# Moving two projection tiles behind the expert lists and taking slot releases out of the router's matmuls

### What does this kernel compute?

```python
def _hier_moe(hn, w_rg, b_rg, w_re, b_re, w_gate, w_up, w_down):
    t = hn.reshape(-1, D_MODEL)
    pg = softmax(t @ w_rg + b_rg)
    pg_top, g_idx = top_k(pg, 1)
    le = (t @ w_re + b_re).reshape(n_tok, N_EXPERT_GROUPS, EXPERTS_PER_GROUP)
    pe = softmax(take_along_axis(le, g_idx[:, :, None], axis=1)[:, 0])
    pe_top, e_idx = top_k(pe, 2)
    w = pg_top * pe_top / sum(pe_top)
    gates = ...                      # w at the two chosen experts, else 0
    a = silu(t @ w_gate[e]) * (t @ w_up[e]) * gates
    return sum_e a @ w_down[e]

def _ple(h, p_i, g, w_proj, w_gate):
    return sigmoid(_rmsnorm(h, g) @ w_gate) * (p_i @ w_proj)

for i in range(2):
    h += mixer_i(_rmsnorm(h, g_mix[i]))
    h += _hier_moe(_rmsnorm(h, g_ffn[i]), ...)
    h += _ple(h, p[i], g_ple[i], ple_w_proj[i], ple_w_gate[i])
```

### Which lines change?

The router's matmuls no longer count used slots on `slot_free`; the next place that counts does so. Projection tile 6 moves behind the first expert list, tile 7 and the drain that counts the projection's slot behind the second list. In their former place stands one matmul of 128x512 constants (`keep_busy(0, 1)`), whose result nobody reads.

```diff
@@ logits(L, k)
             if k == KD - 1:
                 last.then_inc(sem("lg_ps"), 1)
-            else:
-                free_with(last)
@@ moe(L)
             last.then_inc(sem("rank_ps"), 1)
-            project(6, KD)
-            pe.drain().then_inc(sem("slot_free"), 1)
+            keep_busy(0, 1)
 
             pe.wait_ge(sem("sel_tv"), 4 * L + 4)
             list_pair(1, None)
+            project(6, 7)
             list_pair(2, 1)
+            project(7, KD)
+            pe.drain().then_inc(sem("slot_free"), 1)
             pe.wait_ge(sem("prj"), 8 * L + KD)
```

### Where does the old version spend its time?

How to read it: one execution, slowest core, us unless ns; L and a number is a source line. 1 busy time by engine, 2 the same in 40 slices (tenths; PEclk the granted TensorE clock), 3 DMA queues, 4 the chain that set the end, 5 groups by cost and what they waited for, 6 DMA issues and landing times.

```text
span 1129.5 us, 13594 instructions
## 1 busy us (share of the span) xinstructions
PE 1030.0 (91%) x5164; PEld 641.0 (57%) x5164; DVE 368.3 (33%) x941; ACT 191.2 (17%) x393; POOL 124.5 (11%) x170
## 2 busy tenths in 40 slices
PE   7999996999998788999999999999969999788793
PEld 5767664444433335777777777777634444333372
DVE  4555224222222013632236444221422222121154
ACT  2123123111111012221112010001301112111121
POOL 2443001111111101000000000000011111110101
PEclk9999998899999999999999999999969999998996
DMA  9956948699999978933334322343659999999511
GB/s 359 363 153 213 415 184 326 237 420 421 422 420 423 421 319 308 379 112 126 136 112 149 104 99 99 112 144 139 250 208 418 421 420 419 423 421 409 210 83 42
DMA packets 61475, 305.99 MB, mean 271 GB/s; under 512 B 13762, under 2 KB 21154, under 8 KB 29538
## 3 DMA queue, kind: packets, MB, share of 16 engines
q1 hardware_dynamic: 44064, 273.46, 60.5%
q0 software_dynamic: 14656, 25.72, 6.8%
q10 hardware_dynamic: 2690, 5.93, 1.4%
HBM read 308.10 MB, written 21.08 MB: 291 GB/s over the span
## 4 chain that ended last, share of the span: by engine, by line
PE 62%; DMA 22%; issue 7%; POOLq 3%; POOL 2%; DVE 2%; ACT 1%; SPq 0%; ACTq 0%; DVEq 0%
PE ps L1682 17%; DMA ring_sb<-stream 13%; PE ps L1534 13%; PE ps L1730 8%; PE ps L1543 6%; DMA scr_sb<-stream 5%; PE ps L1615 3%; PE ps L1446 3%; DMA hn_rows<-scr_sb 2%; PE ps L1520 2%; POOLq L486 2%; PE ps L1488 2%; DMA scr_sb<-hn_rows,scr_sb 1%; POOL ring_sb L487 1%; PE ps L1631 1%
## 5 line engine op out<-in xcount | busy, mean ns | idle before, releaser
L1682 PE MATMUL ps<-hn_sb,ring_sb 128*128 128x288 f32 x768 | 194.9, 408 | 0.0
L1534 PE MATMUL ps<-ring_sb,scr_sb 128*64 128x512 f32 x704 | 167.8, 627 | 26.4 <-DMA ring_sb<-stream 26.4
L1682 PEld LDWEIGHTS ps<-hn_sb,ring_sb 128*128 128x128 f32 x768 | 142.6, 190 | 37.3 <-DVE hn_sb L749 0.3
L1534 PEld LDWEIGHTS ps<-ring_sb,scr_sb 128*64 128x64 f32 x704 | 54.8, 144 | 135.4 <-issue 135.4
L1050 DVE SCALAR_TENSOR_TENSOR scr_sb<-ps,scr_sb 128x256 f32<-128x256 f32 x32 | 15.5, 484 | 255.4 <-ACT scr_sb L643 255.4
L1730 PE MATMUL ps<-scr_sb,ring_sb 128*128 128x288 f32 x384 | 95.3, 407 | 0.0
L1543 PE MATMUL ps<-ring_sb,scr_sb 128*64 128x512 f32 x352 | 83.8, 609 | 1.1 <-ACT scr_sb L647 0.9
L1730 PEld LDWEIGHTS ps<-scr_sb,ring_sb 128*128 128x128 f32 x384 | 72.2, 190 | 19.4
L1534 PE MATMUL ps<-scr_sb 128*64 128x512 f32 x240 | 71.3, 593 | 0.8 <-DMA scr_sb<-stream 0.8
L1615 PE MATMUL ps<-scr_sb,ring_sb 128*128 128x288 f32 x256 | 64.3, 406 | 0.0
L1138 DVE TENSOR_TENSOR scr_sb<-ps,std_rstd_sb 128x288 f32<-128x288 f32 x48 | 21.8, 453 | 124.4 <-PE ps L1682 124.4
(11 more groups left out here) (276 smaller groups left out, 1225.2 us busy)
## 6 DMA issues: line engine op xcount, KB each, us to landing
ring_sb<-stream SPq DMA_DIRECT2D x188, 1024.0 KB, 16.3
scr_sb<-stream SPq DMA_DIRECT2D x50, 1024.0 KB, 27.3
hn_sb<-stream SPq DMA_DIRECT2D x10, 1024.0 KB, 27.4
ring_sb<-row_pages POOLq DMA_DIRECT2D x64, 128.0 KB, 5.1
scr_sb<-key_pages SPq DMA_DIRECT2D x24, 192.0 KB, 9.0
ring_sb<-key_pages SPq DMA_DIRECT2D x24, 192.0 KB, 5.9
scr_sb<-y_rows POOLq DMA_DIRECT2D x8, 512.0 KB, 5.6
hn_rows<-scr_sb ACTq DMA_DIRECT2D x4, 512.0 KB, 10.0
```

Source lines behind the costliest of these rows:

```text
L1534: last = mm(ps[64 * a:64 * a + 64, 2 + b, :], xT[:, k, 64 * a:64 * a + 64], slot(a + 2 * (k // 4))[:, (k % 4) * 512:(k % 4) * 512 + 512], ...
L1682: last = mm(bank((i + 1) % 4, T), ring(s, (i % 2) * D + k * P, P), hn_t[:, k, :], start=(k == 0), stop=(k == KD - 1))
```

### How fast was the old version?

| | |
|---|---|
| median of 3 runs | 1131.21 us (1130.92 to 1136.72) |
| profiled execution | 1131.21 us, span 1129.5 us |
| PE busy | 1030.0 us (91%) |
| DMA, mean over the span | 271 GB/s; about 420 GB/s where weights stream without a pause (page, part 2) |
| chain that ended last | PE 62%, DMA 22%, issue 7% |
| of it, `ring_sb<-stream` and `scr_sb<-stream` | 13% and 5% |

### What did the forecast say?

The weight stream was taken to set each layer's end; idle stream time moved ahead of the prefetch would lose about 1 us per layer, 2 in all. Forecast 1133.0 us, range 1129.0 to 1138.0.

### Faster or slower?

The kernel now needs 0.65% more time.

The changed kernel takes 1139.59 us (median of 8 runs, 1136.88 to 1140.97) against 1132.26 us of the kernel before in the same comparison: ratio 1.0065, 95% interval 1.0046 to 1.0086, slower by 7.3 us. It lies outside the predicted range of 1129 to 1138. The profiled execution took 1143.73 us (span 1142.1 us), 4.1 us above its median. Of the eleven further executions of the changed kernel, four took more than 1143 us too.

A forecast was written before the change was run, and what follows sets the result against it.

The forecast's parts named there:

- what bounds the stretch: Between router and first expert pair of each layer: the stream sets the layer's end; only stream time lost or won counts.
- some 7 us: TensorE's start after the gather: sooner by this much, freeing slots before the queue needs them, which wins nothing.
- The pause of the stream behind its prefetch: Idle transfer time from about 200 to 211.3 us moves ahead of the prefetch: about 1 us lost per layer.
- the store and the gather run nearly alone: Normalized rows' store (12.19 us) and gather (8.25 us), before beside weight loads, now run nearly alone.
- the order of the lists: Reordering the expert lists between router and gather wins nothing by itself, since the gather waited for the rows.
- when the drain comes: Behind second list (190.05 us) and a tile of 1 to 2 us: near 191 us, bytes near 192.
- strongest rival: Half clock for lists and projection, drain 3 us later in both layers: 1139 us; chance of slower 0.15.
- what lies behind the experts: After each layer's experts: no term given; the sum held only stream time, 2 us in all.

### Why the prediction of a small loss was wrong

**The main cause.** The expert stages end when the weight stream has delivered the last pair of experts, and the change held the stream back: in layer 0 the transfer engines moved 10.05 MB instead of 11.34 between 170 and 215 us, and the last pair's down products began 2.8 us later. Before, the router's matmuls (`logits`) counted the last 1 MB slot of the mixer's output projection as used, and five 1 MB loads left between 172 and 175 us. With that count gone the next one is the drain of the projection `p_i @ w_proj`, which the same change moved behind the second list of rows for the experts (`list_pair`); the loads left at 193 us. Where the new order stayed and only the count was put back, the time was 1132.1 us, that of the kernel before (ratio 0.9988, 0.9972 to 1.0004), against 1139.59 us of the changed kernel. Where only the count was taken out and the drain stayed ahead of the lists, so that the loads left at 186 us, it was 1126.15 us. Where the new order stayed and a matmul at 183 us did the counting, it was 1129.39 us. So it takes both parts of the change to lose: the count gone from the router, and the drain behind the lists.

**Right: what bounds the stretch.** The prediction held that in this stretch only stream time lost or won counts, and that a TensorE that starts sooner wins nothing. In layer 0 the first transposes of gathered rows came 6.8 us sooner (193.19 instead of 199.96 us; "some 7 us" was forecast), the last pair 2.8 us later. The pause of the stream behind its prefetch vanished, as forecast, and reappeared ahead of it.

**Right: the store and the gather run nearly alone.** The landing of the last part of the store of normalized rows, 128 KB, took 3.5 us instead of 12.2, and the first gather of these rows 3.3 us where it took 8.25 us before. The Trainium skill's page "DMA: Bandwidth & Descriptors", section "Issuing engines are not separate DMA queues", says that transfers started by ScalarE, SyncE and GpSimd run on the same 16 DMA engines and interleave. The trace agrees: 12.2 us beside five weight loads and 3.5 us without them, though ScalarE's queue issued the store in both.

**Right: the order of the lists.** It was said to win nothing by itself. With the new order and the count put back the time is the old one: ratio 0.9988, interval 0.9972 to 1.0004.

**Wrong: when the drain comes.** This step failed. The prediction put the drain near 191 us in layer 0: the old end of the second list, 190.05 us, and about 1 us for the one projection tile behind it; bytes from 192 us, loss 1 us per layer. That priced the tile at nearly full clock. It took 2.27 us, because TensorE ran at half its clock from the second list on (2.30 us where the first list took 1.25; granted clock 0.50 between 190 and 195 us). The tile ended at 192.70 us, 1.7 us later than forecast, 0.5 us of that because the router came later in this run; loads left from 192.8 us on, and windows of full transfer began at 195. In layer 1 the tile between the lists and the one behind them both took 2.27 us. The loss was 2.8 us in layer 0 and 2.95 us in layer 1, 5.7 us in all instead of 2. The row that gives this price was there: the second list already took 2.29 us before the change, so the tile behind it should have been priced at half clock.

The prediction named half clock and a drain 3 us later in both layers as its strongest rival, with 1139 us, but left it out of the likeliest case and of its range. That this figure lies within 0.6 us of the measured time is in part luck. Counted from the router, the last tile ended 1.1 us later than forecast in layer 0 and, by the same sum (old end of the second list and 1 us), 2.7 us later in layer 1; another part of the time came from elsewhere.

**Left at nothing: what lies behind the experts.** The sum ended with the stream. The measured 7.3 us exceed the two stages' 5.7 us by 1.6 us, and their cause stays open. In the profiled execution, 4.1 us above the median, TensorE waited 2.12 us for the last result rows of layer 1, the granted clock over the 27 us of that stretch was 0.81 instead of 1.00, and the part from the last down products to the gate took 6.9 us more. That is where the rest can come from; how much of it an ordinary run has was not measured. It is not peculiar to the changed kernel: with the count taken out and the old order kept, which was faster, the profiled execution waited 2.42 us for such rows behind the experts of layer 0, and 24.78 us instead of 22.58 passed there from the last down products to the gate. Nor is it explained that counting at 183 us in the new order gave 1129.39 us, and the drain ahead of the lists in the old order, with the loads 1.5 us later, 1126.15 us (8 and 4 runs, whose times overlap).

**The starting value.** The prediction started from 1131.21 us, the median of three runs of the kernel before; over eight runs it was 1132.26. Of the 6.6 us between forecast and measurement, 1.05 us is this.

### What carries over to other kernels?

In a stage that ends with a stream, add up the bytes that the transfer engines move around a gap, not the moment at which compute starts: here, at 420 GB/s, they gave the differences between the ends of the stage within 0.6 us for every variant, in both layers. A release that is moved behind a chain of short instructions must be priced at the clock that the engine has there; here a row of the old profile showed it. The best start of a prefetch can lie in the middle. Here, loads that left at 172 us slowed a small store and a gather that compute waits for, and the stream then stood with a full ring; loads that left at 193 us left the transfer engines idle first; starts at 185 and 186 us were faster than both.

### What did the runs show of the hardware?

Holding back 1 MB loads until a 1.18 MB store was done cut the landing of its last 128 KB from 12.2 to 3.5 us. Taking away the release that fed the prefetch made the kernel 0.75% faster (ratio 0.9925, 0.9898 to 0.9951) where the loads then left 12 us after the router's sum of squares, and 0.65% slower (ratio 1.0065, 1.0046 to 1.0086) where two projection tiles were moved too and they left 19 us after it. A list of ten matmuls of four columns took 1.25 us at the full clock and 2.30 us at half of it. Ahead of that fall TensorE had waited 1.63 us for VectorE and run one such list and one projection tile (granted clock 0.82 between 185 and 190 us, 0.50 between 190 and 195 us).
